# Two 16-head attentions: v and the turned probabilities in plain fp32, two heads on the two halves of TensorE's columns

### What does this kernel compute?

```
def block(args):                       # fox_attention, for a block of queries
    qi, ci, i = args
    s = jnp.einsum("bqhd,bkhd->bhqk", qi, k).astype(jnp.float32) * scale
    s = s + (ci[..., :, None] - c_bhs[:, :, None, :])
    ...
    s = jnp.where(mask[None, None], s, -jnp.inf)
    p = jax.nn.softmax(s, axis=-1)
    return jnp.einsum("bhqk,bkhd->bqhd", p.astype(v.dtype), v)
```

### What does the change do?

`v` is written once, in float32, straight from PSUM (group kind `rows`), and is no longer split. The turned probabilities of a head are copied from PSUM as they are, the first 512 columns by VectorE (`copy_first`), the other 768 by ScalarE (`copy_rest`), into `pt`, of which there are two per head. `weigh` takes both heads of a pair at once: for each block of 128 keys one plain float32 product for the even head into partitions 0 to 63 and one for the odd head into 64 to 127 of the same bank. It comes after the last scores of a pair and before the turning of the even head. The buffers of the low parts in the staging area go, and with them the moved slots for the tiles of the output weights.

```
     do("gates_sum", GATES_SUM)
-    groups("proj", "fox_v", "h", "v", rows=TB)
-    groups("proj", "fox_v", "h", "v", g=1, rows=TB, reprep=gain("norm_mix_g", 1))
+    groups("rows", "fox_v", "h", "v", rows=TB)
+    groups("rows", "fox_v", "h", "v", g=1, rows=TB, reprep=gain("norm_mix_g", 1))
     do("gates_out", {})
-    groups("proj", "fox_wq", "h", "q", first=True, since=2, scale=HEAD_DIM ** -0.5)
+    groups("proj", "fox_wq", "h", "q", first=True, scale=HEAD_DIM ** -0.5)
     groups("proj", "fox_wq", "h", "q", g=1, scale=HEAD_DIM ** -0.5, ahead=WO_AHEAD, early="fox")
     do("attend", attention_counts("fox"), "fox")
     add("fox_wo", "q", gain=gain("norm_mem_g", 1), fresh=False, after="fox")
...
-    v_hi, v_lo = at("v_hi", [P, TB, D], F32R, R_MID), at("v_lo", [P, TB, D], F32R, R_MID + 16 * KB)
+    v = at("v", [P, TB, D], F32, R_MID)
...
                 for of, piece in TURNED:
                     if of != eo:
                         continue
-                    if eo == EVEN:
-                        pe.wait_ge(turned_lo, a.at("turned_lo", 4 * p + TURNED.index((ODD, piece)) + 1))
-                    elif p:
-                        pe.wait_ge(turned_lo, a.at("turned_lo", 4 * (p - 1) + TURNED.index((EVEN, piece)) + 1))
+                    if p or eo == EVEN:
+                        if piece:
+                            pe.wait_ge(copied_rest, a.at("copied_rest", 2 * p + eo_at(eo)))
+                        else:
+                            pe.wait_ge(copied_first, a.at("copied_first", 2 * p + eo_at(eo)))
                     for j in TURNED_KEYS[piece]:
                         for i in range(j, TB):
-                            c = pt[j][0] + i * P - pt[j][1]
+                            c = pt_cols[j][0] + i * P - pt_cols[j][1]
                             last = pe.transpose(ps[:, ob + c // S, c % S:c % S + P],
                                                 prob[2 * (p % 2) + eo][:, offs[i] + j * P:offs[i] + (j + 1) * P],
                                                 ident[:, :])
                     last.then_inc(turned, 1)
 
-            def weigh(p, eo):
-
-                pe.wait_ge(turned_lo, a.at("turned_lo", 4 * p + (2 if eo == ODD else 4)))
-                if eo == ODD and p:
+            def weigh(p):
+
+                pe.wait_ge(copied_rest, a.at("copied_rest", 2 * p + 2))
+                pe.wait_ge(copied_first, a.at("copied_first", 2 * p + 2))
+                if p:
                     pe.wait_ge(out_lo, a.at("out_lo", p))
 
-                rows = P if eo == ODD else HEAD_DIM
-                n = 0
-                for j, (col, tok) in enumerate(pt):
-                    hi = pt_hi[eo][:, col:col + S - tok]
-                    lo = pt_lo[eo][1][:, col - S:col - tok] if j else pt_lo[eo][0][:, :]
-                    for lhs, mov in ((v_hi, hi), (v_hi, lo), (v_lo, hi)):
-                        last = pe.matmul(ps[0:rows, ob + 3, tok:S], lhs[:, j, p * P:p * P + rows],
-                                         mov, start=n == 0, stop=n == 3 * TB - 1)
-                        n += 1
+                for j, (col, tok) in enumerate(pt_cols):
+                    for eo in (EVEN, ODD):
+                        d = p * P + eo * HEAD_DIM
+                        last = pe.matmul(ps[half_rows(eo), ob + 3, tok:S], v[:, j, d:d + HEAD_DIM],
+                                         pt[eo][p % 2][:, col:col + S - tok], start=j == 0, stop=j == TB - 1)
                 last.then_inc(weighed, 1)
...
-                    weigh(p - 2, ODD)
                 if p == 1:
 
                     pe.wait_ge(psum_read, b.at("psum_read"))
-                if p >= 1:
-                    turn(p - 1, ODD)
+                turn(p - 1, ODD)
                 scores(p, SCORED[3])
                 if p >= 2:
-                    weigh(p - 2, EVEN)
-                if p >= 1:
-                    turn(p - 1, EVEN)
+                    weigh(p - 2)
+                turn(p - 1, EVEN)
...
-            def turned_parts(p, eo, piece):
+            def copy_rest(p, eo):
                 if not 0 <= p < PAIRS:
                     return
-                first, end = TURNED_COLS[piece]
-                act.wait_ge(turned, b.at("turned", 4 * p + TURNED.index((eo, piece)) + 1))
-                if p:
-
-                    act.wait_ge(weighed, b.at("weighed", 2 * p - 1 if eo == ODD else 2 * p))
-                act.activation(pt_hi[eo][:, first:end], flat(ps[:, ob:ob + 3, :], WID)[:, first:end],
-                               ACT.Copy).then_inc(turned_hi, 1)
+                first, end = TURNED_COLS[1]
+                act.wait_ge(turned, b.at("turned", 4 * p + TURNED.index((eo, 1)) + 1))
+                if p >= 2:
+
+                    act.wait_ge(weighed, b.at("weighed", p - 1))
+                act.activation(pt[eo][p % 2][:, first:end], flat(ps[:, ob:ob + 3, :], WID)[:, first:end],
+                               ACT.Copy).then_inc(copied_rest, 1)
...
-                        last = dve.tensor_scalar(t[:, i, :], ps[:, base + i, :], small[:, 4 + i:5 + i], None, ALU.mult)
+                        last = dve.tensor_scalar(v[:, i, S * at:S * at + S], ps[:, base + i, :], small[:, 4 + i:5 + i], None, ALU.mult)
...
-            def turned_parts(p, eo, piece):
+            def copy_first(p, eo):
                 if not 0 <= p < PAIRS:
                     return
-                first, end = TURNED_COLS[piece]
-                if p == 0:
-
-                    dve.wait_ge(shifted, b.at("shifted", 8 if eo == ODD else 16))
-                dve.wait_ge(turned_hi, b.at("turned_hi", 4 * p + TURNED.index((eo, piece)) + 1))
-                lo_of(pt_lo[eo][piece][:, :], flat(ps[:, ob:ob + 3, :], WID)[:, first:end],
-                      pt_hi[eo][:, first:end]).then_inc(turned_lo, 1)
+                first, end = TURNED_COLS[0]
+                dve.wait_ge(turned, b.at("turned", 4 * p + TURNED.index((eo, 0)) + 1))
+                if p >= 2:
+
+                    dve.wait_ge(weighed, b.at("weighed", p - 1))
+                dve.tensor_copy(pt[eo][p % 2][:, first:end], ps[:, ob, first:end]).then_inc(copied_first, 1)
```

### Where does the old version spend its time?

How to read it: one execution, slowest core, us unless ns; L and a number is a source line. 1 busy time by engine, 2 the same in 40 slices (tenths; PEclk the granted TensorE clock), 3 DMA queues, 4 the chain that set the end, 5 groups by cost and what they waited for, 6 DMA issues and landing times.

```text
span 2633.4 us, 31643 instructions
## 1 busy us (share of the span) xinstructions
PE 2610.5 (99%) x12405; PEld 2169.5 (82%) x12405; DVE 1024.4 (39%) x1383; ACT 939.7 (36%) x1300; POOL 1207.0 (46%) x618
## 2 busy tenths in 40 slices
PE   8999999999999999999999999999999999999999
PEld 7887888888888888888888888888888878888887
DVE  7987444112243554441122663311114255421213
ACT  4445443222233564432222423322224256422223
POOL 3656344444444554444444444444444455444442
PEclk9999999999999999999999999999999999999999
DMA  5452522232232214122332333333333322323231
GB/s 166 129 176 96 176 65 88 97 104 96 88 105 88 81 54 163 65 88 96 106 100 89 99 98 97 93 103 95 97 96 97 96 81 68 101 96 96 97 98 62
DMA packets 171583, 262.44 MB, mean 100 GB/s; under 512 B 16434, under 2 KB 80362, under 8 KB 170426
## 3 DMA queue, kind: packets, MB, share of 16 engines
q1 hardware_dynamic: 161162, 236.34, 28.1%
q10 hardware_dynamic: 10288, 24.26, 2.6%
HBM read 254.17 MB, written 11.61 MB: 101 GB/s over the span
## 4 chain that ended last, share of the span: by engine, by line
PE 96%; DVE 2%; ACT 1%; POOL 0%; issue 0%; DMA 0%; ACTq 0%; SPq 0%; DVEq 0%
PE ps L958 82%; PE ps L1062 3%; PE ps L1220 2%; PE ps L984 2%; PE ps L1081 1%; PE ps L1178 1%; PE ps L1203 1%; PE ps L1153 1%; PE ps L1124 0%; POOL w_lo L760 0%; ACT w_hi L1315 0%; PE ps L1185 0%; DVE h_lo L1807 0%; ACT prob L1705 0%; PE ps L1107 0%
## 5 line engine op out<-in xcount | busy, mean ns | idle before, releaser
L760 POOL TENSOR_TENSOR w_lo<-stage,w_hi 128x1024 fp32r<-128x1024 f32 x444 | 1075.1, 2430 | 1268.8 <-ACT w_hi L1315 1268.7
L1315 ACT ACTIVATE w_hi<-stage 128x1024 fp32r<-128x1024 f32 x444 | 462.9, 1056 | 1069.6 <-PE ps L958 1039.8
L958 PE MATMUL ps<-h_hi,w_hi 128*128 128x512 f32 x1848 | 721.5, 390 | 0.1
L958 PE MATMUL ps<-h_hi,w_lo 128*128 128x512 f32 x1848 | 719.7, 389 | 0.0
L958 PE MATMUL ps<-h_lo,w_hi 128*128 128x512 f32 x1848 | 719.6, 389 | 0.0
L958 PEld LDWEIGHTS ps<-h_hi,w_hi 128*128 128x128 f32 x1848 | 347.5, 188 | 72.8 <-DVE h_lo L1807 0.5
L958 PEld LDWEIGHTS ps<-h_lo,w_hi 128*128 128x128 f32 x1848 | 347.5, 188 | 72.3 <-issue 0.5
L958 PEld LDWEIGHTS ps<-h_hi,w_lo 128*128 128x128 f32 x1848 | 347.4, 188 | 72.3
L958 PE MATMUL ps<-mid_hi,w_hi 128*128 128x512 f32 x976 | 379.7, 389 | 0.0
L958 PE MATMUL ps<-mid_lo,w_hi 128*128 128x512 f32 x976 | 379.7, 389 | 0.0
L958 PE MATMUL ps<-mid_hi,w_lo 128*128 128x512 f32 x976 | 379.7, 389 | 0.0
(11 more groups left out here) (273 smaller groups left out, 2795.2 us busy)
## 6 DMA issues: line engine op xcount, KB each, us to landing
stage<-in_ff_w SPq DMA_DIRECT2D x256, 256.0 KB, 2.9
stage<-in_ffn_w_gate SPq DMA_DIRECT2D x88, 256.0 KB, 2.8
stage<-in_ffn_w_up SPq DMA_DIRECT2D x88, 256.0 KB, 3.0
stage<-in_ffn_w_down SPq DMA_DIRECT2D x88, 256.0 KB, 2.8
stage<-in_conv_pw_w SPq DMA_DIRECT2D x48, 256.0 KB, 3.1
stage<-in_conv_w_in SPq DMA_DIRECT2D x48, 256.0 KB, 2.9
stage<-in_attn_w_qkv SPq DMA_DIRECT2D x48, 256.0 KB, 3.0
stage<-in_mem_wk SPq DMA_DIRECT2D x32, 256.0 KB, 3.0
```

The lines of the kernel that those rows point to most:

```text
L760: pool.tensor_tensor(w_lo[:, slot], stage[:, wo_stage(b, j, after)], w_hi[:, slot].bitcast(F32), ALU.subtract).then_inc(tile_lo, 1)
L958: last = pe.matmul(ps[:, banks[n], 0:width], lhs, mov, start=k == 0 and m == 0, stop=k == 2 * tiles - 1 and m == 2)
L1315: act.activation(w_hi[:, slot], stage[:, wo_stage(b, m, after)], ACT.Copy).then_inc(tile_hi, 1)
```

### How fast was the old version?

| | before |
|---|---|
| time, median of 3 runs | 2634.15 us (2633.89 to 2635.64) |
| span of the profiled execution | 2633.4 us |
| granted clock of TensorE, mean | 0.998 |
| busy: PE, PEld | 2610.5 us (99%), 2169.5 us (82%) |
| busy: DVE, ACT, POOL | 1024.4 us (39%), 939.7 us (36%), 1207.0 us (46%) |
| chain that ended last | PE 96%, DVE 2%, ACT 1% |

### What was expected?

The prediction took TensorE to bound the two attentions, the other engines keeping up. Weighing falls from 3.74 to 2.6 us a pair, 1.14 less, 18 us over 16 pairs, so from 2634 to 2616 us, range 2607 to 2641.

### Did it help?

New time over old: 0.9929, so faster.

The changed kernel takes 2615.46 us (2615.14 to 2616.63) beside 2634.37 us (2633.89 to 2635.64) of the kernel before in the same comparison: 18.9 us less, a ratio of 0.9929 with a 95% interval of 0.9916 to 0.9941. The span of the profiled execution is 2613.6 us; PE is busy for 2587.4 us of it (99%), VectorE for 988.7, ScalarE for 916.8 and GpSimd for 1203.9, and PE has 95% of the chain that ended last.

The account below looks back on a forecast made before the run.

Parts of the forecast that it names:

- TensorE sets the pace, so only its own work counts as long as the others keep up: In the two 16-head attentions TensorE is busy 30.00 of 30 us; the other engines lose work, so only TensorE's own execution counts.
- A pair's weighing was 3.74 us: Weighing in the kernel before: odd head's twelve products 1.96 us, even head's 1.78, together 3.74 a pair, 60 over 16 pairs.
- Side by side it costs 2.6 us, as the second head lags by a whole 512-column record: Weighing in the changed kernel: one head's 2.17 us plus a 0.43 us lag makes 2.6 us a pair, 1.14 less.
- column halves behave as row halves do: Weighing on TensorE: overlap was shown for row halves only, two 512-column score products in 0.28 us; column halves taken alike.
- Transposes and scores stay, so no new wait is in the sum: TensorE's other work in the attentions: transposes and scores stay as they were; writing v loses its splits off the path.
- The sum: Both attentions: 1.14 us less a pair, 18 us over 16 pairs, giving 2616 us.
- The other side: no overlap, 2644 us: Weighing: column halves don't overlap, a pair costs 4.33 us, 0.6 more than before, about 2644 us; slower had chance 0.19.

### Why the prediction came true

**The main cause of the 18.9 us is that the two heads' products run side by side on the two halves of TensorE's columns, and it takes VectorE's lighter load for the gain to show.** With the same products issued one head after the other the kernel took 2640.75 us, 25.3 us more than the changed kernel's 2615.46 and 6 more than the 2634.4 of before; a pair's weighing was 3.86 us there and 2.30 in the changed kernel, and 16 times the difference is 25.0 us. Plain fp32 by itself therefore saves no time on TensorE (3.86 us a pair against 3.74 with three split passes); it is the form in which the halves are used here. Whether split passes could alternate as well was not tried. Nor was it tried what ScalarE's lighter load (7.6 us of work a round before, 6.7 after) or the second buffer for the turned probabilities is worth by itself.

Point by point:

- *TensorE sets the pace, so only its own work counts as long as the others keep up.* Right for the kernel before (PE busy for 30.00 of 30 us), but the condition was passed over too lightly. With subtractions added that bring VectorE back to 7.6 us of work in a round, that is for one pair of heads (before 7.6, changed 6.0), the kernel took 2630.39 us: 15 of the 18.9 us were gone, and the round was 8.65 us in both attentions, where the changed kernel has 8.37 and 7.46. Moving those subtractions elsewhere gave 2629.82 us. With the heads issued one after the other the steady rounds were 9.91 us with or without that load, though the whole kernel took 8.1 us more with it (2648.83), for longer waits in the first rounds and a stretch at half clock. So with that load VectorE holds a round at 8.65 us, and this shows where TensorE's own round is shorter. How much exactly the relief of VectorE is worth stays open, as the subtractions only stand in for the old work, with which the kernel before had rounds of 8.47 us in the second attention.
- *A pair's weighing was 3.74 us.* Read from the rows, and right.
- *Side by side it costs 2.6 us, as the second head lags by a whole 512-column record.* The mechanism is right, the lag too large: in the trace of the changed kernel the first weight loads of both heads come together (four at 925.68), and a pair takes 2.30 us, the 2.17 us of one head and 0.13. That column halves behave as row halves do was assumed from the score products, which use row halves; the loads in twos, 0.43 us apart, show it. The Trainium skill (TensorE: Matmul & The Clock Gate, Part 3 on packing small matmuls) says the same of products with few output rows, that distinct column groups run concurrently much as row groups do; the trace agrees, here for plain fp32 and 64 columns, with 2.30 against 3.86 us.
- *Transposes and scores stay, so no new wait is in the sum.* This step failed. The weighing was moved out from between a pair's first scores and the odd head's turning, and so the last scores come before VectorE has shifted the bank of PSUM that they need: 1.62 us from turning to scores instead of 1.21, 0.41 us a round in ten steady rounds, five in each attention, 4.1 us. Putting the first block of the weighing back there took the wait away, but cost 0.15 us a round for the cut and in all gained only 1.65 us (2613.81).
- *The sum.* Forecast 16 times 1.14, 18 us; measured 16 times 1.44, 23.0, less 4.1, 18.9 us, with smaller terms both ways left out (the traces give 18.6 us for the two attentions). The two misses cancelled, and the forecast of 2616 us for 2615.46 is better than its reasoning.
- *The other side: no overlap, 2644 us.* With the heads issued one after the other it was 2640.75: a pair took 3.86 us instead of 4.33, since at the seam between the heads short products still overlap (16 times 0.47, 7.5 us less), while the wait of 0.41 us, which the forecast did not have, added 4.1.

The Trainium skill (TensorEngine Tiling (Array Packing), PSUM Bottleneck) warns that tiling speeds up TensorE and not the emptying of PSUM, and that ScalarE and VectorE should share the copying. The changed kernel shares it so, but no run tests the copies alone. What the run with the added subtractions shows is the like for VectorE's work as a whole, with rounds of 8.65 us set by VectorE while TensorE's weighing stayed as short as in the changed kernel; the subtractions themselves do not read PSUM.

### What carries over to other kernels?

Two products that each fill half of the array's columns are worth alternating: issued in turns a pair of heads ran in 2.30 us, in blocks in 3.86, with nothing else changed. When the engine that is always busy gets faster, work out the round that the next engine can hold (busy time and the waits in its chain), since the gain may need work taken off that one although it had idle time before: with the work put on it again, 15 of the 18.9 us were gone. And when work is moved in a fixed order, look at what it had been covering: the new wait sits where it stood.

### What did the runs show of the hardware?

A plain fp32 product leaves two records, and a 64-column one streams no faster than a 128-column one: 0.43 us a 512-column record in both. What narrow products gain here is only the room beside them. With the heads issued one after the other, the first record of a product for the free half of the columns started before three records of the other half that stand ahead of it in the program, but only at the seam; issued in turns, the products overlapped throughout.

The granted clock makes 1 to 3 us of difference that belongs to no change. In the kernel before it fell to half (0.50, 1.2 GHz) in the second attention, about 2 us after TensorE had waited 1.47 us for VectorE; the stretch, and one near the start:

```profile
46.00:56.00 10.00, 7.67 (x26) 6.43 (x27) 9.96 (x17) 1.68 (x4) 3.17 (x2) 0.66 0.38 123
...
2157.00:2160.00 3.00, 3.00 (x14) 2.16 (x13) 2.90 (x9) 2.15 (x7) 3.00 (x4) 0.50 0.37 98
```

The changed kernel near the start:

```profile
46.00:56.00 10.00, 7.70 (x31) 6.63 (x32) 9.96 (x17) 1.68 (x4) 3.13 (x2) 0.83 0.39 125
```

In the second attention, with waits of 0.40, 0.45 and 1.11 us in its first rounds, it stayed at 1.00. Near the start, where both kernels execute the same, the clock was lower before (0.66 against 0.83), which is the 1.28 us by which the changed kernel led ahead of the first attention: like products are 0.03 us apart at 48 us and 1.24 at 57. At half clock the odd head's weighing in the second attention took 2.53 us (2159.12 to 2161.65) instead of 1.96. With the heads issued one after the other and the subtractions added on VectorE, the clock was at half from 2166 to 2172, about the time of two waits of TensorE of 1.45 and 1.06 us:

```profile
2166.00:2172.00 6.00, 6.00 (x17) 2.71 (x18) 3.83 (x14) 3.15 (x11) 4.78 (x6) 0.50 0.80 292
```

and a weighing took 6.60 us instead of 3.93. Such waits did not always bring it: with the subtractions alone TensorE waited 1.45 and 1.06 us in the like place and then 1.49 us a round, and in its profiled execution the clock stayed at 1.00 there.
